# A hybrid S5 and sparse-attention block: the first stage's transfers in another order

**Profile.** One profiled execution on the slowest core, in us unless ns is written; L12 is line 12 of the kernel. 1 busy time (PEld: TensorE's weight loads), 2 busy tenths in 40 slices (PEclk: granted clock), 3 DMA queues, 4 the chain that ended last, 5 costly groups with the idle time before them and its releaser, 6 DMA issues. The chain is left out here.

```text
span 2905.4 us, 37934 instructions
## 1 busy us (share of the span) xinstructions
PE 2686.6 (92%) x12424; PEld 1744.2 (60%) x12425; DVE 1923.8 (66%) x3265; ACT 1150.9 (40%) x1501; POOL 474.6 (16%) x503
## 2 busy tenths in 40 slices
PE   1977999999999899669999999999999999999968
PEld 1564644444467548436677666667666666776756
DVE  3863579999757845636677666657666665776636
ACT  3201331111133321135555555546555554665522
POOL 0001015210000030141122121121221212221210
PEclk9957999999999899789999999999999999999989
DMA  3253000111110063388889798969797788998832
GB/s 99 44 78 109 30 29 29 41 57 58 38 39 1 3 199 109 105 290 296 302 306 364 276 350 304 322 235 377 266 367 284 274 285 284 369 360 303 289 121 94
DMA packets 277363, 565.57 MB, mean 195 GB/s; under 512 B 48962, under 2 KB 64836, under 8 KB 277284
## 3 DMA queue, kind: packets, MB, share of 16 engines
q1 hardware_dynamic: 239908, 515.50, 50.0%
q0 software_dynamic: 23760, 41.54, 6.1%
q10 hardware_dynamic: 13616, 7.50, 1.1%
HBM read 518.51 MB, written 52.12 MB: 196 GB/s over the span
## 5 line engine op out<-in xcount | busy, mean ns | idle before, releaser
L1511 ACT CAST d_leads<-ring 128x1536 fp32r<-128x1536 f32 x272 | 401.8, 1478 | 308.1 <-PE banks L1864 308.1
L1862 PE MATMUL banks<-d_leads,d_xl 128*128 128x512 f32 x816 | 375.7, 460 | 0.0
L1640 DVE TENSOR_TENSOR d_rests<-ring,d_leads 128x1536 fp32r<-128x1536 f32 x136 | 238.6, 1755 | 173.6 <-ACT d_leads L1511 173.6
L1640 DVE TENSOR_TENSOR rest_y<-ring,d_leads 128x1536 fp32r<-128x1536 f32 x136 | 238.9, 1757 | 140.7 <-ACT d_leads L1511 136.7
L1863 PE MATMUL banks<-d_leads,d_xr 128*128 128x512 f32 x816 | 318.3, 390 | 0.0
L1854 PE MATMUL banks<-ring,d_xf 128*128 128x512 f32 x544 | 263.9, 608 | 3.6 <-issue 3.6
L1511 ACT CAST d_leads<-d_w_d 128x1536 fp32r<-128x1536 f32 x136 | 201.3, 1480 | 101.5 <-PE banks L1864 101.5
L923 PE MATMUL banks<-hT,b_wring 128*128 128x512 f32 x512 | 222.3, 592 | 0.0
L1479 POOL DMA_INDIRECT s_r<-d_y_rows,d_cur x34 | 55.5, 1634 | 990.0 <-ACT d_y_rows L1538 530.0
L1863 PEld LDWEIGHTS banks<-d_leads,d_xr 128*128 128x128 f32 x816 | 153.9, 189 | 61.4 <-issue 32.8
L1862 PEld LDWEIGHTS banks<-d_leads,d_xl 128*128 128x128 f32 x816 | 153.8, 188 | 60.9 <-issue 24.5
(11 more groups left out here) (414 smaller groups left out, 4830.3 us busy)
## 6 DMA issues: line engine op xcount, KB each, us to landing
ring<-w_gate SPq DMA_DIRECT2D x136, 1024.0 KB, 8.7
ring<-w_up SPq DMA_DIRECT2D x136, 1024.0 KB, 10.6
d_w_d<-w_down SPq DMA_DIRECT2D x136, 1024.0 KB, 8.3
b_wring<-w_in SPq DMA_DIRECT2D x7, 2048.0 KB, 8.0
a_x_all<-x SPq DMA_DIRECT2D x8, 512.0 KB, 11.3
s_mix_s<-b_buf SPq DMA_DIRECT2D x16, 256.0 KB, 2.0
s_gate_a<-b_buf SPq DMA_DIRECT2D x16, 256.0 KB, 2.0
c_gate<-s_gate_a SPq DMA_DIRECT2D x16, 256.0 KB, 2.8
```

Of the source, the lines that this page charges most:

```text
L1511: nc.scalar.copy(lead[h % SLOTS], raw(u, t, slice(0, SPLIT))).then_inc(lead_done, 1)
L1640: v.tensor_tensor(rest[h % SLOTS], raw(u, t, slice(0, SPLIT)), lead[h % SLOTS].bitcast(F32), ALU.subtract).then_inc(rest_done, 1)
L1862: mm(to[t], l[:, k, :], lead[h % SLOTS][:, k, :], start=False, stop=False)
```

**Timings so far.**

| What | Value |
|---|---|
| median of three runs | 2906.9 us |
| the profiled execution: its own time, its span | 2907.36 us, 2905.4 us |
| TensorE busy in the span | 2686.6 us (92%) |
| VectorE, ScalarE busy | 1923.8 us (66%), 1150.9 us (40%) |
| mean granted TensorE clock | 0.956 of full speed |
| first matmul that projects u starts, last of that stage's eight banks copied | 72.84 us, 130.78 us |
| first states' matmul, first matmul for y | 156.71 us, 172.27 us |
| y's last bank copied by ScalarE | 232.91 us |
| first matmul of the second stage | 278.66 us |
| from the issue to the landing: all of x (8 x 512 KB), w_u (2048 KB) | 11.3 us each, 16.7 us |

**Reference program.**

```python
h = rmsnorm(r, norm_mix[i])
z = h @ w_in[i]
u_ssm, q, k, v, q_idx, k_idx, w_idx, z_gs, z_ga = split_in(z)
u_ssm = u_ssm.reshape(bsz, seq, SSM_GROUPS, SSM_GROUP)          # 32 groups of 16 channels
y_ssm = s5_scan(u_ssm, lam_re[i], lam_im[i], log_dt[i], b_re[i], b_im[i],
                c_re[i], c_im[i], d_skip[i])                    # 64 complex states per group
y_ssm = jax.nn.gelu(y_ssm)
y_ssm = y_ssm * jax.nn.sigmoid(y_ssm @ w_glu[i] + b_glu[i])
...
# s5_scan: dt = exp(log_dt); lam_bar = exp(lam * dt); b_bar = ((lam_bar - 1) / lam) * b
# state = lam_bar * state + b_bar @ u;  y = real(c @ state) + d_skip * u
...
# attention with an indexer's top keys, gates, output projection, a mixture of
# experts (4 of 32), and a gated per-layer embedding follow; the diff leaves them
```

**Change tried.** SyncE's queue now issues, in this order: the identity, the state parameters in rows of 128 (three small transfers into `tmp`), x, c, the gain, w_u, b, d_skip and b_glu. VectorE widens log_dt, TensorE turns the three rows into bank 5, VectorE copies them to `lam`. u is read back by quarters of eight groups, each after its own store. After the fourth quarter of the states is turned, SyncE issues the load of the second stage's first weights, ahead of the stores of y; the ring that holds them is now allocated before the first stage. The sigmoids of the gate go to the lower half of `flat`. In the second stage the rotary tables go first on SyncE's queue, and TensorE's wait for the first weights is gone.

```diff
+        next_w = wring[:, 0, :].rearrange("p (k n) -> p k n", k=KC)[:, :, 0:NI]
...
+        lam_nat = tmp[0:PAIRS, 0:3 * P].rearrange("j (a q) -> j a q", a=3)
+        dt_nat = tmp[0:PAIRS, 3 * P:3 * P + 2]
...
         @block.sync
         def _(sp):
-            with nc.allow_non_contiguous_dma(reason="parameters laid out by state, a few KB"):
-                sp.dma_start(lam[:, 0, :], lamv(I["lam_re"])).then_inc(lam_in, 16)
-                sp.dma_start(lam[:, 1, :], lamv(I["lam_im"])).then_inc(lam_in, 16)
-                for g in range(2):
-                    sp.dma_start(lam[g * STATE:(g + 1) * STATE, 2, :],
-                                  I["log_dt"][0].rearrange("(j g) -> g j", g=2)[g].unsqueeze(0).broadcast_to([STATE, PAIRS])).then_inc(lam_in, 16)
+            sp.dma_start(ident, I["t_ident"]).then_inc(ident_in, 16)
+            for n, name in enumerate(("lam_re", "lam_im")):
+                sp.dma_start(lam_nat[:, n, :], I[name][0].rearrange("(j g) p -> j (g p)", g=2)).then_inc(lam_in, 16)
+            sp.dma_start(dt_nat, I["log_dt"][0].rearrange("(j g) -> j g", g=2)).then_inc(lam_in, 16)
             for i in range(TT):
                 sp.dma_start(x_all[:, i, :], I["x"][0, i * P:(i + 1) * P, :]).then_inc(x_in[i], 16)
-            sp.dma_start(w_u[:, :, :], I["w_in"][0][:, C_U:C_U + SSM].rearrange("(k p) n -> p k n", p=P)).then_inc(w_in_, 16)
+            for n, name in enumerate(("c_re", "c_im")):
+                for twice in range(2):
+                    sp.dma_start(c_nat[:, n, :, twice, :], I[name][0].rearrange("(b g) h p -> (g h) b p", b=4)).then_inc(c_in, 16)
+            with nc.allow_non_contiguous_dma(reason="parameters laid out by state or channel, a few KB"):
+                sp.dma_start(gain[:, :], I["norm_mix"][0].rearrange("(k p) -> p k", p=P)).then_inc(par_in, 16)
+                sp.dma_start(w_u[:, :, :], I["w_in"][0][:, C_U:C_U + SSM].rearrange("(k p) n -> p k n", p=P)).then_inc(w_in_, 16)
+                sp.dma_start(b_sb[:, 0], I["b_re"][0].rearrange("(j g) p h -> (g p) j h", g=2)).then_inc(b_in, 16)
+                sp.dma_start(b_sb[:, 1], I["b_im"][0].rearrange("(j g) p h -> (g p) j h", g=2)).then_inc(b_in, 16)
+                sp.dma_start(d_sb[:, :], I["d_skip"][0].rearrange("g h -> h g")).then_inc(par_in, 16)
+                sp.dma_start(b_glu[:, :], I["b_glu"][0].rearrange("(k p) -> p k", p=P)).then_inc(par_in, 16)
 
             for b in range(4):
                 sp.wait_ge(u_used, 2 * b + 2)
                 sp.dma_start(S["u"][b * P:(b + 1) * P, :, :], u_ch[:, b]).then_inc(u_out, 16)
-            sp.wait_ge(u_out, 64)
-            for s in range(STEP):
-                sp.dma_start(u_grp[s * GCH:(s + 1) * GCH, :, :],
-                             S["u"][:, s, :].rearrange("(g h) c -> h g c", h=GCH)).then_inc(u_back, 16)
+                sp.wait_ge(u_out, 16 * (b + 1))
+                for s in range(STEP):
+                    sp.dma_start(u_grp[s * GCH:(s + 1) * GCH, 8 * b:8 * b + 8, :],
+                                 S["u"][b * P:(b + 1) * P, s, :].rearrange("(g h) c -> h g c", h=GCH)).then_inc(u_back, 16)
 
             sp.wait_ge(k_diag, 1)
             sp.dma_start(S["k"].rearrange("g h n -> h g n"), k_sb[:, :, :]).then_inc(k_out, 16)
@@ -193,11 +204,15 @@
             sp.wait_ge(u_ready, 8)
             sp.dma_start(w_u[:, 0:4, :], I["w_glu"][0].rearrange("(k p) n -> p k n", p=P)).then_inc(glu_w, 16)
 
+            sp.wait_ge(s_turned, 4)
+            sp.dma_start(next_w, I["w_in"][0].rearrange("(k p) n -> p k n", p=P)[:, :, C_QI:C_QI + NI]).then_inc(ni_in, 16)
...
             for b in range(4):
                 sp.wait_ge(y_used, 2 * b + 2)
                 for s in range(STEP):
                     sp.dma_start(S["y"][:, s, :].rearrange("(g h) c -> h g c", h=GCH)[:, 8 * b:8 * b + 8, :],
                                  y_grp[s * GCH:(s + 1) * GCH, 8 * b:8 * b + 8, :]).then_inc(y_out[b], 16)
+            sp.wait_ge(ni_in, 16)
...
-                if i == 3:
-                    with nc.allow_non_contiguous_dma(reason="parameters laid out by state, a few KB"):
-                        act.dma_start(b_sb[:, 0], I["b_re"][0].rearrange("(j g) p h -> (g p) j h", g=2)).then_inc(b_in, 16)
-                        act.dma_start(b_sb[:, 1], I["b_im"][0].rearrange("(j g) p h -> (g p) j h", g=2)).then_inc(b_in, 16)
-                        act.dma_start(ident, I["t_ident"]).then_inc(c_in, 16)
-                        for n, name in enumerate(("c_re", "c_im")):
-                            for twice in range(2):
-                                act.dma_start(c_nat[:, n, :, twice, :], I[name][0].rearrange("(b g) h p -> (g h) b p", b=4)).then_inc(c_in, 16)
-                        act.dma_start(d_sb[:, :], I["d_skip"][0].rearrange("g h -> h g")).then_inc(par_in, 16)
-                        act.dma_start(gain[:, :], I["norm_mix"][0].rearrange("(k p) -> p k", p=P)).then_inc(par_in, 16)
-                        act.dma_start(b_glu[:, :], I["b_glu"][0].rearrange("(k p) -> p k", p=P)).then_inc(par_in, 16)
                 act.wait_ge(x_in[i], 16)
                 nc.scalar.activation(u_grp[:, 0:D // CHUNKS, :].rearrange("p g c -> p (g c)"), x_all[:, i, :], ACT.Square, accum_out=ssq[:, 0, i:i + 1]).then_inc(ssq_done, 1)
...
-                nc.scalar.activation(flat[:, 4 * SEQ + n * HALF:4 * SEQ + (n + 1) * HALF], psb[n][:, :], ACT.Sigmoid,
+                nc.scalar.activation(flat[:, n * HALF:(n + 1) * HALF], psb[n][:, :], ACT.Sigmoid,
...
-            dve.wait_ge(lam_in, 64)
+            dve.wait_ge(lam_in, 48)
+            o.tell(v.tensor_copy(lam_nat[:, 2, :].rearrange("j (g p) -> j g p", g=2), dt_nat.unsqueeze(2).broadcast_to([PAIRS, 2, STATE])), dt_wide)
+            dve.wait_ge(lam_tr, 1)
+            o.tell(v.tensor_copy(lam[:, :, :].rearrange("p a j -> p (a j)"), psb[5][:, 0:3 * PAIRS]), lam_used)
...
-            pe.wait_ge(c_in, 16 * 5)
+            pe.wait_ge(ident_in, 16)
+            pe.wait_ge(lam_in, 48)
+            pe.wait_ge(dt_wide, 1)
+            for n in range(3):
+                last = nc.tensor.transpose(psb[5][:, n * PAIRS:(n + 1) * PAIRS], lam_nat[:, n, :], ident[0:PAIRS, 0:PAIRS])
+            last.then_inc(lam_tr, 1)
+
+            pe.wait_ge(c_in, 16 * 4)
...
+                if n == 5:
+                    pe.wait_ge(lam_used, 1)
...
-            pe.wait_ge(u_back, 16 * STEP)
+            pe.wait_ge(u_back, 16 * 4 * STEP)
...
-        wring = sb("wring", [P, 2, KC * HALF])
+        sb("wring_place", [P, 2, KC * HALF])
...
+            for t, name in ((cos, "t_cos"), (sin, "t_sin")):
+                sp.dma_start(t[:, :, :], I[name].rearrange("(t p) n -> p t n", p=P)).then_inc(rope_in, 16)
...
-                sp.dma_start(wv(n % 2)[:, :, 0:width], w3[:, :, c:c + width]).then_inc(w_in_[n % 2], 16)
+                if n:
+                    sp.dma_start(wv(n % 2)[:, :, 0:width], w3[:, :, c:c + width]).then_inc(w_in_[n % 2], 16)
...
-            for t, name in ((cos, "t_cos"), (sin, "t_sin")):
-                act.dma_start(t[:, :, :], I[name].rearrange("(t p) n -> p t n", p=P)).then_inc(rope_in, 16)
...
-            pe.wait_ge(w_in_[0], 16)
...
-            norm_and_ssm(nc, I, S, hT, y2T, psb, const)
+            with nc.sbuf_tensor("w_br_place", [P, 4, D], F32):
+                with nc.sbuf_tensor("b_wring", [P, 2, KC * HALF], F32) as wring:
+                    pass
```

More of the change, by code:

```diff
@@ L98, in tell, with norm_and_ssm @@
         self.eng.wait_ge(sem, self.said[sem.name])
-def norm_and_ssm(nc, I, S, hT, y2T, psb, const):
+def norm_and_ssm(nc, I, S, hT, y2T, wring, psb, const):
     ctx, sems = ExitStack(), []
@@ L141, in norm_and_ssm @@
         x_in, w_in_, par_in = [sem(f"x_in{i}") for i in range(TT)], sem("w_in"), sem("par_in")
-        lam_in, b_in, c_in = sem("lam_in"), sem("b_in"), sem("c_in")
+        lam_in, b_in, c_in, ident_in = sem("lam_in"), sem("b_in"), sem("c_in"), sem("ident_in")
+        dt_wide, lam_tr, lam_used, ni_in = sem("dt_wide"), sem("lam_tr"), sem("lam_used"), sem("ni_in")
         dve_step, act_step = sem("dve_step"), sem("act_step")
@@ L493, in _ @@
                 o.tell(v.tensor_tensor(to, cs(gel[:, b * SEQ + t * HALF:b * SEQ + (t + 1) * HALF]),
-                                       cs(flat[:, 4 * SEQ + n * HALF:4 * SEQ + (n + 1) * HALF]), ALU.mult), y2_done)
+                                       cs(flat[:, n * HALF:(n + 1) * HALF]), ALU.mult), y2_done)
         @block.tensor
@@ L579, in norm_and_ssm, with attention @@
     clear_sems(nc, sems)
-def attention(nc, I, S, hT, y2T, oT, w_br, psb, const):
+def attention(nc, I, S, hT, y2T, oT, w_br, wring, psb, const):
     ctx, sems = ExitStack(), []
@@ L891, in _ @@
                     if t == 0:
-                        pe.wait_ge(w_in_[kind % 2], 16 * (kind // 2 + 1))
+                        pe.wait_ge(w_in_[kind % 2], 16 * (kind // 2 + kind % 2))
                     if n >= 4:
@@ L912, in _ @@
                 if m % 8 == 0:
```

(9 more changed lines are left out.)

**Effect.** New time over old: 0.9819, so faster.

| What | Before | After |
|---|---|---|
| median of four runs | 2906.64 us (2903.61 to 2909.08) | 2853.7 us (2852.85 to 2854.9) |
| the profiled execution: its own time, its span | 2907.36 us, 2905.4 us | 2853.3 us, 2851.3 us |
| mean granted TensorE clock | 0.956 | 0.961 |

The ratio of after to before is 0.9819, with a 95% interval of 0.9802 to 0.9836; the kernel is 52.9 us faster by the medians, where 43 us were forecast.

A forecast was written before the change was run, and what follows sets the result against it. It took the kernel, where changed, as bound by a chain of transfers and engines in line, not one engine; gains of 31 + 5.6 + 6.7 = 43 us gave 2864 us, range 2848 to 2878.

The forecast's parts named there:

- The front, forecast as 31 us: Kernel start: with parameters in rows and x there at 16 us, u's projection starts about 31 us earlier.
- The step that failed: At the start: evictions wait for b_glu, behind 7 MB in one queue, estimated at 31 us.
- The middle, forecast as 5.6 us: Before y: TensorE's 11.0 us wait for u goes, but Toeplitz blocks gate y; k's store wait falls 9.1 to 3.5.
- Y as long as before, at clock 0.50: In y: it takes as long as before, at clock 0.50, since a gap of some 11 us stays before it.
- a chance of 15 us if it stayed full: In y: if the clock stays full through y, up to 15 us more are won.
- Stores of y held back by the load ahead, without harm: End of y: first quarters' stores come later, but TensorE needs 60 us for y, so the last quarter sets the end.
- The second stage, forecast as 6.7 us: Second stage's start: the 11.8 us wait for the first weights shrinks to the barrier, winning about 6.7 us.
- The way to a slower kernel: u's projection, begun on a colder TensorE, stays at clock 0.50 for 57 us, costing up to 52 us; slower: chance 0.02.

**Why the prediction came out as it did.**

The forecast was 2864 us, from 43 us of gain in three terms (31 + 5.6 + 6.7); 2853.7 us were measured, 52.9 less than before. The main cause is that small transfers no longer stand in front of large ones that the engines need. In the first 38 us of the kernel this is worth 35.0 us of the shift: the loads of the state parameters element by element held the queue that issues x for 21.7 us, and ScalarE stood still for 15.4 us while it issued the others between its Squares. With the first put back alone the kernel took 24.4 us more, with the second alone 13.6 us more; in their traces u's projection began 22.8 and 13.0 us later, together 35.8, close to the 35.0. In the kernel with the first put back not only x came late: VectorE's chain on the state parameters began 22.2 us later as well, and the norm stood behind that chain.

**The front, forecast as 31 us: right mechanism, term too small.** The step that failed was that the evictions of x would wait for the last small transfer, b_glu, until 31 us. It landed at 27.6 us, and the evictions began at 28.34 us, straight after ScalarE had scaled x; the projection began 35.0 us earlier, 4.0 more than the term. At the 415 GB/s of x, 7 MB take some 17 us; for the rest of the 31 us the forecast gave no row. The chain after the change is bound by engines: VectorE's small operations on the state parameters (4.95 to 18.95 us), then the norm, then ScalarE. The forecast had VectorE's chain only move along; before, VectorE stood idle for 12.4 us between this chain and the norm, and after it does not. A further 1.7 us came from the projection starting at full clock. The change's front does not ensure that: among the altered kernels that keep this front, two (u read back at once, tables issued by ScalarE) had a granted clock of 1.00 in the first 4.2 us of the projection and two (TensorE kept busy ahead of y, weights loaded in the second stage), run on another chip, 0.59 and 0.61. What decides it is not shown.

**The middle, forecast as 5.6 us: right path, and a size that came out partly by luck.** It was said that TensorE's wait of 11.0 us for u goes away without y starting as much earlier, as the Toeplitz blocks gate y. The wait for them grew from 5.7 to 13.9 us, and y started 5.5 us earlier beyond what u's last copy had given. With u read back at once, the states' matmuls came 13.1 us later and y only 7.4 us. But the forecast took all 5.6 us from the wait for k's store, from 9.1 to 3.5 us; that wait fell to 4.8 us, which gives 4.3, and the other 1.2 us came from the read-back of the Toeplitz blocks (14.9 us from its issue to y's first matmul before, 13.8 after), which the forecast did not count.

**Y as long as before, at clock 0.50: right outcome, wrong reason.** The forecast laid the low clock to the gap in front of y and left a chance of 15 us if it stayed full. With the gap filled by repeated matmuls the clock was 1.00 through it and in y's first microsecond, fell 1.2 us after y's start and was 0.50 from there to y's end, and the kernel was no faster (2855.4 us). So y's own matmuls don't hold the clock of 2.4 GHz, whether a gap or work at full clock stands before them. A wait of 1.4 us was left in that kernel, but it does not explain 58 us: in the changed kernel u's projection ran at 1.00 behind a wait of 2.8 us, and where the projection began cold, at 0.59, it was back at full clock 4.2 us later. The Trainium skill, in "TensorE: Matmul & The Clock Gate", section "HAM oscillation — how this bites in real kernels", explains drops of the clock by waits for data between bursts of matmuls; the gap of 13.9 us with a mean clock of 0.69 agrees, but y does not follow from it, as the experiment shows. Which property of y's matmuls does it was not tried.

**Stores of y held back by the load ahead, without harm: right.** With that load taken out, y's first quarter reached its gate 2.7 us earlier, though that kernel was 2.0 us behind at u, and the last copy of y was not earlier at all (191.99 us, 190.10 with the load).

**The second stage, forecast as 6.7 us: too small, and this step missed a part of the change.** The time to the first matmul was sized well: it came 48.6 us earlier, 6.4 beyond the 42.2 us at y. But the sum left out the move of the rotary tables to the head of SyncE's queue, and 5.0 us more were won behind the first matmul. Before, the last of the tables landed 15.5 us after its issue and VectorE's first rotation began at 287.9 us, 9.3 us after TensorE's first matmul; after, 3.2 us and 6.3 us. The weights and the tables are two bounds of the same start, so their prices don't add: with the tables alone put back the kernel took 12.1 us more, with the weights alone 7.8 us. From the last copy of y to the first score it was 97.2 us before and 85.8 after; with the tables put back it was 96.0, with the weights put back 95.2. So the load of the weights ahead was worth 1.2 us by itself, the move of the tables 2.0, and both together 11.4. The Trainium skill, "DMA: Bandwidth & Descriptors", section "Issuing engines are not separate DMA queues", says that transfers issued by different engines interleave on the same 16 DMA engines. The traces agree: issued by ScalarE at once, the second table of 192 KB still took 15.1 us beside 4 MB on the other queue.

**The way to a slower kernel,** a projection at clock 0.50 throughout, did not come about: it ran at 1.00 from its start, and where the start was cold it cost 1.6 to 1.7 us.

What stays open: the shift at the scores' start is 53.6 us, then 52.2 to 52.4 until the attention's first softmax, and 54.1 at the end. The softmax stage took 187.9 us after and 190.4 before (first to last start of ScalarE's Exp), though the diff leaves it alone. The five kernels slower by 7.8 us or more had 189.2 to 190.8, the one with TensorE kept busy 187.9. No run tells why.

**What to carry to other kernels.**

Look at how long each issue holds its queue, not at the bytes: a few KB element by element in front of a large load delay it by far more than their share, and an engine that issues such loads between its own work stands still meanwhile. When a transfer is moved ahead, ask what else its consumer waits for: here weights and tables bounded the same start, and either alone was worth 1 to 2 us of 11. A wait that vanishes from the list is not yet a gain; see whether the next one has grown by as much.

**What the runs showed of the hardware.**

- Behind four loads of together 24 KB in single elements the eight issues of x held their queue for 21.2 to 21.7 us, behind rows for 3.98. Bytes were not the limit: from 10 to 20 us of the kernel before the busy share of the DMA engines was 0.05, at 0 GB/s by the profile. The same parameters in rows were issued in 0.41 to 0.42 us each and landed within 1.5 to 1.9 us. Which of the four loads does it was not tried.
- An issue that moves as little as the one before it can take 16 times as long: 7.17 us for b_im behind 0.44 us for b_re on ScalarE's queue, while x and w_u were moving.
- The granted clock fell to 0.50 in y, though TensorE was busy and had run at 1.00 before it but for a wait of 1.4 us; y's first microsecond still ran at 1.00; it came back in the gate's matmuls (0.91 over 194.5 to 225 us in the kernel after).
- The first 4.2 us of the projection, 2 to 3 us after dense work, ran at a clock of 1.00 in three traces and at 0.59 and 0.61 in two others of the same front.
